# Reordering the beginning and the attention heads of a three-layer block, with seven projection pieces as 512-column products

**Profile.** How to read it: one execution, slowest core, us unless ns; L and a number is a source line. 1 busy time by engine, 2 the same in 40 slices (tenths; PEclk the granted TensorE clock), 3 DMA queues, 4 the chain that set the end, 5 groups by cost and what they waited for, 6 DMA issues and landing times.

```text
span 881.4 us, 12424 instructions
## 1 busy us (share of the span) xinstructions
PE 869.4 (99%) x4842; PEld 745.3 (85%) x4842; DVE 621.3 (70%) x788; ACT 443.3 (50%) x591; POOL 77.5 (9%) x114
## 2 busy tenths in 40 slices
PE   9899999999999999999999999999999999999997
PEld 8878888888888888778888888879987888888886
DVE  6899877766666668947666666675665876676675
ACT  5686554433333477746333333364555844434432
POOL 3483110000000020011000000010000200000000
PEclk9999999999999999999999999999999999999999
DMA  9574355565555263266555555547443356555541
GB/s 296 180 238 153 121 187 190 177 206 192 191 190 196 98 218 109 97 213 241 191 191 191 191 190 190 190 144 239 144 144 96 116 182 228 191 180 201 190 144 48
DMA packets 98393, 155.86 MB, mean 177 GB/s; under 512 B 4143, under 2 KB 73420, under 8 KB 98348
## 3 DMA queue, kind: packets, MB, share of 16 engines
q1 hardware_dynamic: 95644, 149.37, 50.6%
q0 software_dynamic: 1648, 5.80, 2.1%
q10 hardware_dynamic: 1056, 0.07, 0.1%
HBM read 153.62 MB, written 1.09 MB: 176 GB/s over the span
## 4 chain that ended last, share of the span: by engine, by line
PE 93%; DVE 3%; SPq 1%; issue 1%; DMA 1%; ACT 1%; DVEq 0%; POOLq 0%; POOL 0%; ACTq 0%
PE psum L2034 21%; PE psum L1940 17%; PE psum L1941 16%; PE psum L1942 16%; PE psum L2037 11%; PE psum L2525 2%; PE psum L2555 1%; PE psum L1999 1%; PE psum L2634 1%; PE psum L2538 1%; PE psum L1961 1%; DMA raw<-in_ab_w_in 1%; PE psum L2004 1%; PE psum L2000 1%; PE psum L2299 1%
## 5 line engine op out<-in xcount | busy, mean ns | idle before, releaser
L1268 DVE TENSOR_TENSOR w_lo<-raw,w_hi 128x2048 fp32r<-128x2048 f32 (+3 forms) x116 | 260.2, 2252 | 88.5 <-ACT w_hi L762 45.0
L2034 PE MATMUL psum<-h_both,w_hi 128*128 128x512 f32 x800 | 199.3, 391 | 0.0
L2034 PEld LDWEIGHTS psum<-h_both,w_hi 128*128 128x128 f32 x800 | 146.2, 188 | 27.7
L762 ACT ACTIVATE w_hi<-raw 128x2048 fp32r<-128x2048 f32 (+2 forms) x71 | 129.6, 1838 | 38.9 <-PE psum L1942 30.5
L1940 PE MATMUL psum<-w_hi,g_hi 128*128 128x512 f32 x368 | 144.6, 393 | 0.0
L1941 PE MATMUL psum<-w_lo,g_hi 128*128 128x512 f32 x368 | 143.7, 390 | 0.0
L1942 PE MATMUL psum<-w_hi,g_lo 128*128 128x512 f32 x368 | 143.3, 389 | 0.0
L780 ACT ACTIVATE w_hi<-raw 128x2048 fp32r<-128x2048 f32 x66 | 125.9, 1912 | 23.9 <-PE psum L1942 23.9
L2037 PEld LDWEIGHTS psum<-h_both,w_lo 128*128 128x128 f32 x800 | 109.1, 190 | 7.8
L2037 PE MATMUL psum<-h_both,w_lo 128*128 128x256 f32 x800 | 111.5, 282 | 0.0
L950 ACT ACTIVATE g_hi<-g_mul 128x512 fp32r<-128x512 f32 x32 | 20.3, 635 | 163.2 <-DVE g_mul L1587 163.2
(11 more groups left out here) (303 smaller groups left out, 1142.7 us busy)
## 6 DMA issues: line engine op xcount, KB each, us to landing
raw<-in_ffn_w SPq DMA_DIRECT2D x64, 1024.0 KB, 5.3
raw<-in_w_qkv SPq DMA_DIRECT2D x12, 1024.0 KB, 5.1
raw<-in_ab_w_in SPq DMA_DIRECT2D x11, 1024.0 KB, 6.5
raw<-in_w_gate SPq DMA_DIRECT2D x11, 1024.0 KB, 5.4
raw<-in_w_up SPq DMA_DIRECT2D x11, 1024.0 KB, 5.4
raw<-in_w_down SPq DMA_DIRECT2D x11, 1024.0 KB, 5.7
raw<-in_ab_w_out SPq DMA_DIRECT2D x4, 1024.0 KB, 4.8
raw<-in_c_w_out SPq DMA_DIRECT2D x4, 1024.0 KB, 6.5
```

The source lines that it names most:

```text
L762: ins = act.activation(dst, src, ACT.Copy)
L1268: ins = dve.tensor_tensor(dst, src, high, ALU.subtract)
L2034: pe.matmul(bank(b + f), wh[:, k, cs], h_both[:, k, :, :].rearrange("p u s -> p (u s)"), start=k == 0, stop=False, skip_group_check=True)
```

**Starting point.**

| | before |
|---|---|
| time, median of 3 runs | 883.74 us (883.2 to 884.0) |
| profiled execution: time, span | 883.21 us, 881.4 us |
| TensorE busy | 869.4 us (99%) |
| VectorE busy | 621.3 us (70%) |
| ScalarE busy | 443.3 us (50%) |
| TensorE from 36 to 60 us: busy, granted clock | 20.97 of 24.00 us, 0.93 |
| VectorE from 36 to 60 us, from 60 to 85 us: busy | 23.51 of 24.00 us, 23.99 of 25.00 us |
| TensorE from 617 to 671 us (query and key pieces with their heads): busy | 53.87 of 54.00 us |
| VectorE, ScalarE from 617 to 671 us: busy | 35.79 us, 33.73 us |

**Reference program.**

```python
# layer 1: mLSTM heads (q, k from a centred convolution) beside spatial gating
p = rms_norm(x, ab_norm) @ ab_w_in
qk, va, oa, gates, uv = split(p)
qk = silu(centred_dwconv(qk, conv_w))
h_fwd, h_bwd = mlstm_scan(q, k, v, log_i, log_f), ...      # per head, decay masks from the gates
x = x + concat([rms_norm(h_fwd + h_bwd) * sigmoid(oa), gelu(u) * (ws @ rms_norm(gelu(vb)) + bs)]) @ w_out
x = x + square(relu(rms_norm(x) @ ffn_w1)) @ ffn_w2
# layer 2: latent attention, 16 heads, softmax over all 256 keys
x = x + mla_mixer(rms_norm(x, c_norm), ...)
x = x + square(relu(rms_norm(x) @ ffn_w1)) @ ffn_w2
x = rms_norm(x, final_norm)
# the second block ("second layer" of the change): 16 heads of 64, keys of chunk 0..c, learned bias
q, k, v = split_heads(rms_norm_2(x, g_pre_mix), w_qkv)
p = softmax(q @ k.T / 8 + bias)
x = x + rms_norm_2((p @ v) @ w_o, g_post_mix)
x = x + rms_norm_2((silu(h @ w_gate) * (h @ w_up)) @ w_down, g_post_ffn)
```

**Modification.** There are three parts.

- Beginning: the load of the fourth piece is issued between the small vector loads instead of behind them and the gate biases. ScalarE makes the high parts of both P_VA pieces before the first two sets of convolution taps, and that of P_VB's first before the third; VectorE makes both low parts of P_VA ahead of the first convolution.
- Heads of the latent attention: the output projection's filler products (`c_fill`) come behind the transposes and the value products of an iteration instead of ahead of them.
- Query and key pieces 0 to 6 of the second block: each stationary weight block meets high and low activations side by side in one product of 512 columns, and then the low weights in one of 256. A piece fills banks 6 and 7, VectorE adds the two halves with a reduction into g_act before the scaling, and the next piece waits for that reduction (`qk2_summed`). The work of a pair of heads stands between two pieces instead of inside one. ScalarE and VectorE take the heads' steps in another order. Piece 7 stays as it was, in bank 7.

```diff
@@ -399,6 +399,7 @@
             [sem(f"{n}{i}") for i in range(2)]
             for n in ("scores", "maxed", "exped", "normed", "pturned", "pcopied", "pv")]
         evac_qk2 = sem("evac_qk2")
+        qk2_summed = sem("qk2_summed")
         evac_v2 = sem("evac_v2")
         bias_ready = sem("bias_ready")
 
@@ -571,16 +572,19 @@
                 sp.dma_start(parts[:, ks, :], SRC[P_QK][:, ks, :]).then_inc(first_part[c] if c < 3 else arrived[0], 16)
             for n in range(1, RING):
                 load_static(n)
-            for name in VEC:
-                if name != "ab_norm":
-                    load_vec(sp, name).then_inc(vecs_loaded, 16)
+            names = [name for name in VEC if name != "ab_norm"]
+            for name in names[:6]:
+                load_vec(sp, name).then_inc(vecs_loaded, 16)
+            load_static(RING)
+            for name in names[6:]:
+                load_vec(sp, name).then_inc(vecs_loaded, 16)
             sp.dma_start(ws_raw[:, :, :], d["ab_ws"][0].rearrange("g t s -> t g s")).then_inc(ws_loaded, 16)
             sp.wait_ge(rows_zero, 1)
             for g in range(4):
                 q, back = g % 2, g // 2
                 sp.dma_start(gb_col[back * QUAD:back * QUAD + A_H, q:q + 1],
                              d["ab_gate_b"][0, g * A_H:(g + 1) * A_H].unsqueeze(1)).then_inc(ab_small, 16)
-            for n in range(RING, RING + 3):
+            for n in range(RING + 1, RING + 3):
                 load_static(n)
             sp.dma_start(vg_row, d["ab_v_g"][0].partition_broadcast(P)).then_inc(vg_loaded, 16)
             sp.dma_start(pos_i[:, :], d["positions"][0].rearrange("(t p) -> p t", p=P),
@@ -873,9 +877,12 @@
                 ins.then_inc(taps_ready, 1)
 
             act.wait_ge(cols_ready, 2)
-            for j in range(1, 4):
-                hi(P_QK + j + RING)
-                conv_taps(j - 1)
+            hi(P_VA)
+            hi(P_VA + 1)
+            conv_taps(0)
+            conv_taps(1)
+            hi(P_VB)
+            conv_taps(2)
             act.wait_ge(rstd_ready, JOB_AT["ab1"] + 1)
             hi(P_VA + RING)
             conv_taps(3)
@@ -1123,15 +1130,21 @@
 
 
             for j in range(8):
+                between = 2 <= j < 7
+                if between:
+                    hi(P_QK2 + j + RING)
+                    for h in (2 * j - 6, 2 * j - 5):
+                        if h >= 0:
+                            copy_pt(h)
                 for h in (2 * j - 4, 2 * j - 3):
                     if h >= 0:
                         exp2(h)
-                for h in (2 * j - 6, 2 * j - 5):
-                    if h >= 0:
+                if j == 7:
+                    for h in (2 * j - 6, 2 * j - 5):
                         copy_pt(h)
                 if j in (5, 7):
                     mix_hi(T_2MIX, (j - 5) // 2, at_pv[1], OUT2[(j - 5) // 2])
-                if j < 7:
+                if j < 2:
                     hi(P_QK2 + j + RING)
             for p in range(6, H2 // 2 + 1):
                 for h in (2 * p, 2 * p + 1):
@@ -1427,19 +1440,19 @@
 
             qk_out(0)
             qk_out(1)
-            lo(4)
+            lo(P_VA)
+            lo(P_VA + 1)
             dve.wait_ge(cols_ready, 2)
             dve.tensor_tensor(gain2[:, :], cols[:, VEC["final_norm"]:VEC["final_norm"] + KB],
                               cols[:, VEC["g_pre_mix_2"]:VEC["g_pre_mix_2"] + KB], ALU.mult)
             conv(0)
             qk_out(2)
-            lo(5)
+            lo(P_VB)
             conv(1)
             qk_out(3)
-            lo(6)
-            lo(7)
+            lo(P_VB + 1)
             conv(2)
-            lo(8)
+            lo(P_U)
             conv(3)
 
             def weigh(u):
@@ -1770,22 +1783,31 @@
                 normalise(h, 1, psm2, pinv2, [prob2[:, h % 4, 0:P], prob2[:, h % 4, P:3 * P]])
 
             for j in range(8):
-                if j >= 2:
+                if j == 7:
                     bias_max(2 * j - 4)
                     bias_max(2 * j - 3)
-
                 dve.wait_ge(piece_used, P_QK2 + j + 1)
                 dst = (kT2 if j % 2 else qT2)[:, 2 * (j // 2):2 * (j // 2) + 2, :]
-                dve.scalar_tensor_tensor(out=dst, in0=bank(6 + j % 2).rearrange("p (b t) -> p b t", b=2),
-                                         scalar=1.0 if j % 2 else float(HD2) ** -0.5,
+                src = bank(7).rearrange("p (b t) -> p b t", b=2)
+                if j < 7:
+                    src = g_act[:, 2, :].rearrange("p (b t) -> p b t", b=2)
+                    if j >= 1:
+                        dve.wait_ge(evac_qk2, j)
+                    dve.tensor_reduce(src, sums_of(6), AX.X, ALU.add).then_inc(qk2_summed, 1)
+                    dve.wait_ge(qk2_summed, j + 1)
+                dve.scalar_tensor_tensor(out=dst, in0=src, scalar=1.0 if j % 2 else float(HD2) ** -0.5,
                                          in1=r_row[:, :].unsqueeze(1).to_broadcast([P, 2, S]),
                                          op0=ALU.mult, op1=ALU.mult).then_inc(evac_qk2, 1)
+                if 2 <= j < 7:
+                    bias_max(2 * j - 4)
+                    bias_max(2 * j - 3)
+                    lo(P_QK2 + j + RING)
                 if j >= 2:
                     normalise2(2 * j - 4)
                     normalise2(2 * j - 3)
                 if j in (5, 7):
                     mix_lo(T_2MIX, (j - 5) // 2, OUT2[(j - 5) // 2])
-                if j < 7:
+                if j < 2:
                     lo(P_QK2 + j + RING)
             for p in range(6, H2 // 2):
                 bias_max(2 * p)
@@ -2593,11 +2615,11 @@
             for i in range(C_H + 3):
                 if i < C_H:
                     c_scores(i)
-                c_fill(i)
                 if 0 <= i - 2 < C_H:
                     c_turn(i - 2)
                 if 0 <= i - 3 < C_H:
                     c_pv(i - 3)
+                c_fill(i)
                 c_late(i)
                 if i == 1:
                     c_values(1, 1).then_inc(piece_used, 1)
@@ -2674,13 +2696,19 @@
 
             for j in range(8):
                 split(P_QK2 + j)
-                if j >= 2:
-                    pe.wait_ge(evac_qk2, j - 1)
+                if j >= 1:
+                    pe.wait_ge(qk2_summed, j)
+                if j < 7:
+                    stationary_both((P_QK2 + j) % RING, 6)
+                    if j >= 2:
+                        begin2(j - 2)
+                        end2(j - 2)
+                    continue
                 for i in range(4):
-                    stationary_slice((P_QK2 + j) % RING, T_2, 6 + j % 2, i)
-                    if j >= 2 and i == 1:
+                    stationary_slice((P_QK2 + j) % RING, T_2, 7, i)
+                    if i == 1:
                         begin2(j - 2)
-                    if j >= 2 and i == 3:
+                    if i == 3:
                         end2(j - 2)
 
             def o2_cols(j, tb, h):
```

**Predicted.** TensorE was taken to bound the kernel, idling only 12 us in all. Beginning 2.0 us gained, latent heads nothing, pieces net 1.1 us lost: 0.9 us gained, so 882.8 us, range 880.6 to 885.2 us.

**Outcome.** Change in run time: +0.33%.

The changed kernel takes 886.12 us (median of 8 runs, 885.72 to 886.92) against 883.22 us of the kernel before in the same session (882.75 to 884.0): a ratio of 1.0033, 95% interval 1.0025 to 1.0042. It is 2.9 us slower, where 0.9 us gained was forecast. The profiled execution's span went from 881.4 to 884.3 us, so the two traces hold the whole difference.

The account below looks back on a forecast made before the run.

Parts of the forecast that it names:

- The pieces' waits: Query and key pieces: TensorE waits about 1.5 us before pieces 1 and 2, 3.0 us lost; later reductions are covered.
- The pieces' gain: Query and key pieces: seven save 1.1 us by 512-column products, and one switch fewer in five saves about 0.8 us.
- The latent heads: Reordered latent heads: TensorE has no idle time worth naming there and the same products, so nothing was counted.
- The beginning: Beginning: low-part waits of 3.0 us vanish, but TensorE then waits for weighed scores; 2.0 us gained, not 4.7.
- The lower clock: Beginning, behind the second low-part wait: granted clock averaging 0.93 over 24 us costs some 1.7 us more.
- The way to the slower side that was named: Weighed scores met no earlier and clock falling after the pieces' two new waits: about 885.5 us; chance of slower 0.14.

**Why the prediction was wrong.**

The changed kernel took 886.12 us against 883.22 us, 0.33% slower; 882.8 us was forecast, with 885.2 us as the upper bound. The main cause of the loss is that the new query and key pieces hold two PSUM banks at once, always the same two, so that TensorE cannot begin a piece before VectorE has added up the one before. With those pieces alone in the old kernel the time was 885.64 us; with all of the change but them it was 883.69 us; and with all of the change, but the second piece in two other banks, 882.75 us (ratio 0.9996 to the kernel before, 0.9987 to 1.0005).

The forecast was 0.9 us gained and the result 2.9 us lost, so it missed by 3.8 us. Three of its terms share this, read from the two profiles: the pieces 1.5 us, the beginning 1.5 us, the latent heads 0.8 us. No single one explains the miss.

- **The pieces' waits: the step that failed is that the heads' work covers the reduction behind every later piece.** Said: two waits of about 1.5 us where no heads' work stands between pieces, and none after that. Measured: 1.51 and 1.41 us of idle time in front of the second and third piece. But after the third piece only the first pair's scores are there (0.93 us against a reduction of 1.22 us that begins at the same time), and TensorE waits 0.55 us more. A wait also costs more than the idle time shown: from start to start the first two pieces took 7.22 and 7.23 us, and 5.55 and 5.59 us where the second had banks of its own, so these two waits cost 3.3 us. The sum put 3.0 us for all waits. With the third (the interval behind the third piece grew from 6.80 to 7.24 us although its products became 0.16 us shorter) an estimate from these distances is 3.9 us.
- **The pieces' gain: the products as said, the switch mis-sized.** Said: 1.1 us by wider products and 0.8 us by one switch between kinds of product fewer, 1.9 us together. The products held: a piece of 48 products of 256 columns took 5.76 us, as wider products it takes 5.60 us, and the 5.55 and 5.59 us above answer to 5.75 and 5.76 us before. The switch did not: the three intervals behind the fifth piece shrank from 24.74 to 24.12 us, 0.21 us each, which leaves about 0.05 us for it and not the 0.16 us put in. Net the stage lost 2.64 us, where 1.1 us was put in.
- **The latent heads: put at nothing, cost 0.77 us.** The step was "no idle time there, and the same products, so nothing changes". Full use of TensorE by the old order does not show that another order stays full: the filler products were what TensorE did while VectorE normalised. With them behind the transpositions, a transposition waits 0.38 us for its rows at the end of the run of heads, and the stretch takes 88.67 us instead of 87.90 us; with the old order put back it took 87.88 us. About 0.2 us more come at the eighth head, whose transposition is held by VectorE in the same way. The remaining 0.2 us were not traced to a place.
- **The beginning: right mechanism, too large.** Said: the waits for low parts go away, TensorE then meets VectorE's full queue at the weighed scores, and 2.0 us of 4.7 us remain. That TensorE meets it there is shown by two further runs with the new beginning, in which the clock stayed at 1.00: it waits 1.73 and 1.74 us for the weighed scores. But the waits for low parts did not go: of 3.0 us 2.3 us are left, 2.05 us of it further on. And what remains is small: 0.48 us between the two profiles. Over all profiles the end of that stage is at 89.81 and 90.03 us with the old beginning, at 89.33 to 89.86 us (four kernels) with the new one, and these ranges overlap. Two kernels with the new pieces and the old heads, which differ in the beginning alone, took 885.64 us with the old one and 885.49 us with the new one, which is within the noise. So the gain is about half a microsecond at most, and the times do not show that there is one. The weighed scores came only 0.46 us earlier, because VectorE, formerly full, now waits 1.09 and 0.72 us for ScalarE's high parts. ScalarE makes them behind the fourth set of convolution taps, which begins at 50.93 us instead of 50.01 us, since the second low part now stands ahead of the convolutions in VectorE's queue. That ScalarE also holds the scores was named; its price was not worked out.
- **The lower clock: counted as a cost, and it was none.** Some 1.7 us were put down to a granted clock of 0.93 between 36 and 60 us. The old kernel with only the pieces changed ran that stretch at 1.00, with the same beginning. TensorE then waited 4.6 us for low parts instead of 3.0 us and came to the end of the stage at 90.03 us, against 89.81 us at 0.93. The new beginning shows the same: the changed kernel had 0.86 from 60 to 72 us and took the weighed scores at 67.90 us without a wait; with the old pieces and 1.00 in that stretch TensorE waited 1.73 us and took them at 68.13 us. The time that the slower products took would have been a wait for VectorE.
- **The way to the slower side that was named: near in number, not the reason.** Said: about 885.5 us if the weighed scores come no earlier and the clock falls behind the two new waits. The clock did fall, to 0.93 from 60 to 85 us, but the stage still ended 0.48 us earlier than before. The loss lies 500 us later, in the pieces; that 885.5 us is near the 886.12 us measured is luck.

The Trainium skill, Perfetto Trace Analysis, section Optimization Strategy, says that the same gap repeating on the engine that should be saturated can mean too little SBUF or PSUM for the next tile. The trace agrees: gaps of 1.51 and 1.41 us in front of two pieces, and none there when one of them had banks of its own.

The three parts add up: -0.48 + 0.77 + 2.64 = 2.93 us, the difference of the two spans being 2.9 us.

**What to carry to other kernels.**

When a wider product takes the second of two alternating banks, it takes the double buffering with it: price the eviction for each pair of neighbours separately, by the work that stands between just these two, and do not take the steady state for the first ones. Take the price from start to start, as the idle time shown was smaller here (2.92 us against 3.3 us). A second bank pair for a single piece was enough here to turn 886.12 us into 882.75 us. And an engine that is 99% busy in one order owes this to what fills its waits; moving the filler needs the producer's time worked out at the new place.

**What the runs showed of the hardware that was not expected.**

The granted clock in the beginning does not follow from the kernel alone: with the same beginning, and after the same wait of 1.98 us at 45 us, the stretch from 36 to 60 us was at 0.93 in one profile and 1.00 in another, as this view of windows shows (us, then busy us of TensorE, its weight loads, VectorE, ScalarE and GpSimd, clock, share and rate of the DMA), here for the old kernel with the new pieces:

```profile
36.00:60.00 24.00, 19.40 (x88) 15.31 (x87) 23.51 (x23) 20.05 (x31) 22.15 (x21) 1.00 0.75 242
```

Before the change TensorE was busy 20.97 us there at 0.93, here 19.40 us at 1.00, and VectorE 23.51 us both times: the engine that limits the stretch did not notice.

With the new beginning it is the same from 60 to 85 us, first the changed kernel and then the one with the old pieces:

```profile
60.00:85.00 25.00, 23.86 (x114) 19.80 (x115) 23.24 (x49) 21.90 (x31) 10.38 (x6) 0.93 0.41 134
```

```profile
60.00:85.00 25.00, 22.08 (x113) 18.45 (x114) 23.06 (x49) 22.12 (x32) 10.43 (x6) 1.00 0.40 130
```

Their stages end at 89.33 and 89.56 us: here too the lower clock did not lengthen the stage.
